# Channel statistics of a convolution LayerNorm: sums of chunk pairs made on GpSimd before TensorE

**Trace summary.** One profiled execution on the slowest core, in us unless ns is written; L12 is line 12 of the kernel. 1 busy time (PEld: TensorE's weight loads), 2 busy tenths in 40 slices (PEclk: granted clock), 3 DMA queues, 4 the chain that ended last, 5 costly groups with the idle time before them and its releaser, 6 DMA issues.

```text
span 2559.0 us, 39399 instructions; the slowest of 8 cores (2545.7 to 2559.0 us)
## 1 busy us (share of the span) xinstructions
PE 2436.7 (95%) x11908; PEld 1144.1 (45%) x11908; DVE 1891.6 (74%) x3170; ACT 1203.9 (47%) x1918; POOL 1293.4 (51%) x1055
## 2 busy tenths in 40 slices
PE   4296999999999999999999999999999999999998
PEld 2042444444444444444444444444444444454645
DVE  6894595877959687795968769596876959693851
ACT  4362372644527264452725445272544527263533
POOL 4771173552908255290825529082552908264543
PEclk9597999999999999999999999999999999999999
DMA  9999484664747365464746546474654646474777
GB/s 182 227 133 215 162 208 171 188 210 153 243 146 233 148 200 181 152 226 147 231 148 196 183 150 229 148 231 149 194 185 150 229 148 223 149 221 153 232 239 239
DMA packets 78991, 483.16 MB, mean 189 GB/s; under 512 B 11808, under 2 KB 12064, under 8 KB 29760
## 3 DMA queue, kind: packets, MB, share of 16 engines
q1 hardware_dynamic: 72352, 432.90, 48.4%
q0 software_dynamic: 5712, 45.12, 12.0%
q10 hardware_dynamic: 720, 2.62, 0.3%
HBM read 478.30 MB, written 55.82 MB: 209 GB/s over the span
## 4 chain that ended last, share of the span: by engine, by line
PE 90%; DMA 5%; DVE 2%; issue 2%; ACT 1%; POOL 0%; DVEq 0%; ACTq 0%; POOLq 0%; SPq 0%
PE bank L486 88%; DMA sb_wring<-wblk 2%; DMA sb_wring<-wscr 2%; DVE bank L714 1%; PE bank L940 1%; DMA sb_rb<-wblk 1%; PE bank L809 1%; PE bank L806 1%; DVE sb_stat L1004 0%; DVE sb_xr L1002 0%; ACT sb_mix L842 0%; DVE sb_xr L1044 0%; DVE sb_xr L1047 0%; ACT sb_rb L899 0%; DVE sb_vext L600 0%
## 5 line engine op out<-in xcount | busy, mean ns | idle before, releaser
L763 DVE SCALAR_TENSOR_TENSOR bank<-sb_vext,sb_params,bank 128x512 f32<-128x512 f32 (+1 forms) x1856 | 1169.6, 718 | 0.0
L486 PE MATMUL bank<-sb_wring,sb_rb 128*128 128x512 bf16 (+1 forms) x4160 | 912.8, 381 | 10.7 <-DMA sb_wring<-wscr 10.7
L486 PE MATMUL bank<-sb_hT,sb_wring 128*128 128x512 bf16 (+2 forms) x4320 | 888.0, 368 | 20.4 <-DMA sb_wring<-wblk 14.7
L486 PEld LDWEIGHTS bank<-sb_hT,sb_wring 128*128 128x128 bf16 x4320 | 423.2, 98 | 482.3 <-issue 29.3
L486 PEld LDWEIGHTS bank<-sb_wring,sb_rb 128*128 128x128 bf16 (+1 forms) x4160 | 406.6, 98 | 507.9 <-issue 24.3
L922 POOL TENSOR_TENSOR sb_stat<-sb_stat,sb_cst 128x1 f32<-128x1 f32 x128 | 70.8, 553 | 976.5 <-DVE sb_stat L920 976.5
L977 ACT ACTIVATE sb_rtmp<-bank 128x512 f32<-128x512 f32 (+2 forms) x544 | 308.7, 571 | 187.5 <-PE bank L486 184.9
L978 ACT ACTIVATE sb_rb<-sb_rtmp 128x512 bf16<-128x512 f32 (+2 forms) x544 | 323.3, 604 | 41.0 <-ACT sb_rtmp L977 2.1
L486 PE MATMUL bank<-sb_xT,sb_wring 128*128 128x512 bf16 (+2 forms) x1504 | 317.7, 366 | 0.0
L1002 DVE TENSOR_TENSOR sb_xr<-bank,sb_xr 128x512 f32<-128x512 f32 x130 | 89.6, 689 | 303.6 <-PE bank L486 303.6
L486 PE MATMUL bank<-sb_wring,sb_mix 128*128 128x512 bf16 (+1 forms) x1040 | 231.2, 382 | 13.8 <-ACT sb_mix L857 13.5
(11 more groups left out here) (87 smaller groups left out, 1786.5 us busy)
## 6 DMA issues: line engine op xcount, KB each, us to landing
sb_wring<-wscr SPq DMA_DIRECT2D x335, 1024.0 KB, 5.0
sb_xr<-xp SPq DMA_DIRECT2D x64, 512.0 KB, 8.0
yp<-sb_xr SPq DMA_DIRECT2D x64, 512.0 KB, 7.6
sb_wring<-wblk POOLq DMA_DIRECT2D x15, 1024.0 KB, 18.3
sb_xT<-xpt POOLq DMA_DIRECT2D x14, 1024.0 KB, 12.1
wscr<-sb_wring SPq DMA_DIRECT2D x9, 1024.0 KB, 15.9
wscr<-wblk POOLq DMA_DIRECT2D x8, 1024.0 KB, 28.8
wscr<-sb_rb SPq DMA_DIRECT2D x4, 1024.0 KB, 19.1
```

Of the source, the lines that this page charges most:

```text
L486: ins = q.eng.matmul(o, l(), r(), start=first and i == 0, stop=last and i == len(items) - 1)
L763: yield Op(dve, tap(Tp), lambda e: e.scalar_tensor_tensor(out=o.ap[:, 0:Tp], in0=src.ap[:, k:k + Tp], scalar=wk, in1=p.ap[:, 0:Tp], op0=AL ...
```

**Timings so far.**

| | before |
|---|---|
| median of 3 runs | 2561.28 us (2560.08 to 2562.16) |
| the profiled execution's own time | 2560.03 us |
| its span on the slowest core | 2559.0 us (eight cores: 2545.7 to 2559.0) |
| TensorE (PE) busy | 2436.7 us, 95% of the span |
| VectorE (DVE) busy | 1891.6 us, 74% |
| ScalarE (ACT) busy | 1203.9 us, 47% |
| GpSimd (POOL) busy | 1293.4 us, 51% |
| chain that ended last | PE 90%, DMA 5%, DVE 2%, issue 2% |

**Task.**

```python
def conv_mixer(v_ext, conv_w, conv_b, ln_g, ln_b):
    y = lax.conv_general_dilated(v_ext, conv_w, ...,          # depthwise, causal, width 31
                                 feature_group_count=CONV_WIDTH)   # 512 channels
    y = layer_norm(y + conv_b, ln_g, ln_b)                    # mean and variance over the 512 channels
    return jax.nn.silu(y)

def trunk_layer(...):
    z = x @ w_in + b_in                                       # 1024 -> 512 | 512 | 512
    u, a, g = ...
    v = a * jax.nn.sigmoid(g)
    mix = jnp.concatenate([pool_mixer(u_ext, ...), conv_mixer(v_ext, ...)], axis=-1)
    h = layer_norm(DN_ALPHA * x + mix @ w_out + b_out, ln1_g, ln1_b)
    f = jnp.square(jax.nn.relu(h @ w_up)) @ w_down            # 1024 -> 4096 -> 1024
    y = layer_norm(DN_ALPHA * h + f, ln2_g, ln2_b)
```

**Change tried.** For each pair of channel chunks (0, 1) and (2, 3), GpSimd adds the two f32 chunks into one bf16 operand, and adds their two f32 squares, which ScalarE still makes, into another. TensorE multiplies two operands by the ones for each sum instead of four. ScalarE's four bf16 copies are gone, the squares are f32 in two buffers of their own, and four bf16 buffers are left of eight.

```diff
@@ -302,7 +302,8 @@
         tmps = [sb(f"tmp{i}", [128, TT]) for i in range(4)]
         lnq = sb("lnq", [128, TT])
         lnA = sb("lnA", [128, TT])
-        btmp = [sb(f"btmp{i}", [128, TT], BF16) for i in range(8)]
+        btmp = [sb(f"btmp{i}", [128, TT], BF16) for i in range(4)]
+        sqf = [sb(f"sqf{i}", [128, TT]) for i in range(2)]
         rtmp = [sb(f"rtmp{i}", [128, TT]) for i in range(2)]
         stat = [sb(f"stat{i}", [128, 18]) for i in range(10)]
         us = sb("us", [128, 4, PH + TS])
@@ -334,6 +335,7 @@
         LQ = P(lnq, "lnq")
         LA = P(lnA, "lnA")
         BT = [P(t, "btmp") for t in btmp]
+        SQ = [P(t, "sqf") for t in sqf]
         RT = [P(t, "rtmp") for t in rtmp]
         ST = [P(t, "stat") for t in stat]
         UMs = [P(us[:, c, :], f"ums{c}") for c in range(4)]
@@ -544,8 +546,9 @@
                 self.d = [Val(DB[c], 1) for c in range(4)]
                 self.mix = [Val(MIX[c], 2 * self.nch) for c in range(8)]
                 self.bk = {}
-                self.cb = [Val(BT, 1) for _ in range(4)]
-                self.qb = [Val(BT, 1) for _ in range(4)]
+                self.cb = [Val(BT, 1) for _ in range(2)]
+                self.qb = [Val(BT, 1) for _ in range(2)]
+                self.ready = [0, 0]
                 self.s1 = Val(C[0], 5)
                 self.s2 = Val(C[1], 1)
                 ch = range(self.nch)
@@ -791,25 +794,44 @@
                          a0 + [cv["params"]], self.accs, 6)
 
             def prep(self, c):
+
+                self.ready[c // 2] += 1
+                if self.ready[c // 2] == 2:
+                    S.spawn(self.pairsum(c // 2))
+                    S.spawn(self.pairsq(c // 2))
+                return
+                yield
+
+            def pairsum(self, p):
                 T = self.T
-                a, cb, qb = self.acc[c], self.cb[c], self.qb[c]
-                yield Op(act, ac(T), lambda e: e.copy(out=cb.ap[:, 0:T], in_=a.ap[:, 0:T]), [a], [cb], 2)
-                yield Op(act, ac(T), lambda e: e.activation(out=qb.ap[:, 0:T], in_=a.ap[:, 0:T], func=AF.Square), [a], [qb], 2)
+                a, b, cb = self.acc[2 * p], self.acc[2 * p + 1], self.cb[p]
+                yield Op(pool, 0.23 + 0.00203 * T, lambda e: e.tensor_tensor(out=cb.ap[:, 0:T], in0=a.ap[:, 0:T], in1=b.ap[:, 0:T], op=ALU.add),
+                         [a, b], [cb], 2)
+
+            def pairsq(self, p):
+                T = self.T
+                s = [Val(SQ, 1), Val(SQ, 1)]
+                for i in range(2):
+                    a = self.acc[2 * p + i]
+                    yield Op(act, ac(T), lambda e: e.activation(out=s[i].ap[:, 0:T], in_=a.ap[:, 0:T], func=AF.Square), [a], [s[i]], 2)
+                qb = self.qb[p]
+                yield Op(pool, 0.23 + 0.00203 * T, lambda e: e.tensor_tensor(out=qb.ap[:, 0:T], in0=s[0].ap[:, 0:T], in1=s[1].ap[:, 0:T],
+                                                                             op=ALU.add), s, [qb], 1)
 
 
             def stats(self):
                 T = self.T
 
                 def fn(q):
-                    for c in range(4):
+                    for c in range(2):
                         q.deps([self.cb[c].phys, cv["ones"].phys], [self.s1.phys] if c == 0 else [])
-                        q.eng.matmul(self.s1.ap[:, 0:T], ones_bf[:], self.cb[c].ap[:, 0:T], start=c == 0, stop=c == 3)
-                    for c in range(4):
+                        q.eng.matmul(self.s1.ap[:, 0:T], ones_bf[:], self.cb[c].ap[:, 0:T], start=c == 0, stop=c == 1)
+                    for c in range(2):
                         q.deps([self.qb[c].phys], [self.s2.phys] if c == 0 else [])
-                        ins = q.eng.matmul(self.s2.ap[:, 0:T], ones_bf[:], self.qb[c].ap[:, 0:T], start=c == 0, stop=c == 3)
+                        ins = q.eng.matmul(self.s2.ap[:, 0:T], ones_bf[:], self.qb[c].ap[:, 0:T], start=c == 0, stop=c == 1)
                     return ins
 
-                yield Op(pe, mm(8, T), fn, self.cb + self.qb + [cv["ones"]], [self.s1, self.s2], own=True)
+                yield Op(pe, mm(4, T), fn, self.cb + self.qb + [cv["ones"]], [self.s1, self.s2], own=True)
                 S.spawn(self.lnconv())
                 if not self.last:
                     tiles[self.m + 1].may_conv()
```

**Predicted.** TensorE was taken to bound the kernel from the third tile on. 14 us saved by fewer statistics matmuls, less 3 us lost, gave 11 us, so 2550.5 us, in 2546 to 2558 us.

**Outcome.** About level: a run takes 0.34% more time than it did.

The change took 2573.52 us (median of 20 runs, 2558.65 to 2896.88) against 2561.73 us for the kernel before beside it: 1.0034 times the time, 95% interval 1.0024 to 1.0045, so slower where 11 us less was forecast. Three later series gave 0.9993 (0.9982 to 1.0003), 1.0022 (1.0007 to 1.0037) and 1.0022 (1.0000 to 1.0044).

What follows compares the result with a forecast made beforehand.

Steps and rivals of the forecast that it cites:

- The gain: TensorE's statistics: four of eight matmuls removed, 0.87 us saved in each of 15 full tiles, 14 us with the half tiles.
- Their operands are still ready in time: From the third tile on: a matmul removed comes off the end, as the adds finish some 2 us later and nothing waits.
- the 6.5 us of slack: Steady tile before the change: last square ended at 1022.5 us, statistics matmuls began at 1029.05 us, 6.5 us spare.
- the loss in the first tile: First tile: four adds on the still busy GpSimd push the statistics or pool maps back by 2 to 4 us.
- what the wait for weights swallows: First tile: the following wait for weights may absorb part of the 2 to 4 us delay; no size given.
- The strongest way to the other side: GpSimd's list: an add delays work gating TensorE, 1.5 us a tile, 25 us, about 2572 us; slower had chance 0.07.
- TensorE's clock: From the third tile on: TensorE taken as busy for all of a 151.7 us period at full clock.

**Why the prediction was wrong.**

**Main cause.** In the first tile GpSimd has no time to spare, and from the same list, fixed when the program is built, it issues the first four transfers that copy weights into the scratch. The change put more ahead of that issue: the four adds of the pair sums, a wait of 4.0 us of one of them for ScalarE's squares, and, by the new order of the list, a fourth add of a bias row to residual rows where three had stood. So the issue came at 118.84 us instead of 108.90 us, and the transfer engines, which bound this part, were busy for 0.35 of the stretch from 100 to 120 us instead of 0.97. That put the third tile 11.3 us later (485.81 instead of 474.55 us) and took back what the shorter matmul lists give.

Three edits show it. With the old statistics in the first tile and pair sums in all others, the issue came at 109.78 us and the kernel took 0.9948 and, on another chip, 0.9950 times the time before. With pair sums in every tile and the four row adds moved behind the issue, it came at 110.06 us and the kernel took 2547.0 to 2548.8 us in six of seven runs, 0.9943 and 0.9954 times the time before. With pair sums in the first tile alone the kernel lost 10 us (2571.7 and 2572.5 us against 2562.6). How the 9.9 us part between the adds, the wait and the fourth row add was not measured. In each run the end of TensorE's statistics moved together with the transfers. That the transfers decide is read from the run with the row adds moved: TensorE was still 8 us late there at the first tile's transposes (149.99 against 141.89 us) and level with before at the third tile.

**What made it slower than no change.** In 14 of the 18 comparable runs of the first measurement, pairs of neighbouring cores at a mean granted clock of about 0.969 came in 10 to 18 us behind the slowest of the others; a later profile that caught two such pairs shows 0.81 from about 220 to 380 us and full speed after it. Such pairs came in 12 of 21 runs of the change on one chip, in 3 of 5 with pair sums in the first tile alone, in none of 26 of the kernel before (one came near), and in none of 8 runs of the change on another chip. The runs with pair sums in the first tile alone show that it needs no pair sum in later tiles. With a start-up as early as before it came in 1 of 10 runs. What in the start-up sets it off is open.

**Step by step.**

- The gain was right. Four matmuls less were to save 0.87 us in each full tile: the period went from 149.42 to 148.55 us, exactly that, and the kernels whose first transfers were early again came out 12 to 15 us faster.
- "Their operands are still ready in time" was right for the steady tiles: the second add ended at 1032.15 us and the matmuls began at 1037.72 us, so 5.6 of the 6.5 us of slack were left.
- The step that failed is the loss in the first tile, put at 2 to 4 us less what the wait for weights swallows. That is no more than the own time of the adds (four of 1.26 us), and it left out the transfers whose issue stands behind them. GpSimd had no time to spare there; its one new gap, 4.0 us, was an add waiting. The issue came 9.9 us later and TensorE's statistics ended 15 us later (118.2 instead of 103.3 us). The following wait for weights swallowed nothing, because those weights came by the delayed transfers: the wait for weights from scratch grew from 14.8 to 21.1 us.
- "The strongest way to the other side" named the right mechanism, an add in GpSimd's fixed list that waits for something late and holds the window sums and a transfer's issue, but priced it at 1.5 us in every tile. It happened in the first tile only, for 10 us; in the steady tiles GpSimd idled 17.5 to 20.7 us on either side of the adds. That the time forecast for this way, 2572 us, is close to the measured median is luck: the loss in the first tile alone brings about 2560 us, and the rest is the pairs of cores at a lower clock.
- The forecast held TensorE's clock as given. It was, except for the pairs at 0.81, which the rows of the kernel before did not show and which decided that the sign was slower.

**What to carry to other kernels.**

Work moved to an engine that is half idle on average must be priced in the stage where that engine is full: look there for what stands ahead of it in the list, what it waits for, and what is issued behind it, above all transfers in a stage that transfers bound. A list that a program orders anew can also move work that nobody touched, here the fourth row add. A start-up that differs from the steady part needs its own line in the sum, or its own code path; here leaving the first tile as it was, or moving four unrelated adds in it, was worth 12 to 15 us, all of the gain. When a median and a profile disagree, list every core's time and granted clock in every run before explaining the profile.

**What the runs showed of the hardware.**

Before it all four had sat in a wait for weights of 6 to 9 us, at whose end the clock was 0.50, and had then resumed back-to-back matmuls, cores 2 and 3 within 1.4 us of each other, 4 and 5 within 3.2 us. The other four had waited too, 5 to 9 us, and their pairs, which kept 1.00, resumed 3.9 and 5.6 us apart. But in an execution with pair sums in the first tile alone, on the same chip, cores 4 and 5 resumed 0.2 us apart and kept 1.00 while cores 6 and 7, 2.4 us apart, fell to 0.81, so closeness alone doesn't make it.

The Trainium skill, in "TensorE: Matmul & The Clock Gate", Part 1 (the clock gate), tells of a peak-current limiter that takes a whole die to 13/16 of the clock and holds it there while the load of dense matmuls lasts. The level agrees: 13/16 is 0.8125, and the trace has 0.81. That this limiter is at work here is not shown, and the reach and the hold differ: in this execution a pair was taken and not the die, and it was let go at about 380 us although the matmuls went on at full density (from 450 to 2300 us at 1.00); the measurement decides.
